# A transformer step on one core: mixed rows held in SBUF, expert gate and up matrices in 8 KB runs, three kept blocks, pair rows added by GpSimd

**Profiler page.** One profiled execution on the slowest core, in us unless ns is written; L12 is line 12 of the kernel. 1 busy time (PEld: TensorE's weight loads), 2 busy tenths in 40 slices (PEclk: granted clock), 3 DMA queues, 4 the chain that ended last, 5 costly groups with the idle time before them and its releaser, 6 DMA issues. The chain is left out here.

```text
span 1067.3 us, 13966 instructions
## 1 busy us (share of the span) xinstructions
PE 999.7 (94%) x5099; PEld 603.9 (57%) x5099; DVE 568.4 (53%) x1313; ACT 228.8 (21%) x453; POOL 207.8 (19%) x271
## 2 busy tenths in 40 slices
PE   4999999999999999999999999999989999985867
PEld 2567776876655555666665666555555555543422
DVE  4577758043788678777769342246544222322217
ACT  4120001000345454444421000121211111100103
POOL 2350000010692001111111511121121333331100
PEclk9999999999999999999999999999999999987989
DMA  9851210340543342232222831661999999999996
GB/s 322 285 165 55 79 46 34 96 141 6 174 137 121 119 156 82 79 119 79 80 79 80 309 94 40 230 185 64 381 401 374 408 408 408 406 406 406 404 370 269
DMA packets 102820, 216.07 MB, mean 202 GB/s; under 512 B 8630, under 2 KB 64372, under 8 KB 102624
## 3 DMA queue, kind: packets, MB, share of 16 engines
q1 hardware_dynamic: 90000, 187.06, 48.7%
q0 software_dynamic: 11936, 25.45, 7.0%
q10 hardware_dynamic: 816, 2.66, 0.6%
HBM read 203.71 MB, written 23.02 MB: 212 GB/s over the span
## 5 line engine op out<-in xcount | busy, mean ns | idle before, releaser
L2101 PE MATMUL pair<-hT_region,ring_region 128*128 128x512 f32 x192 | 98.3, 594 | 0.0
L995 POOL TENSOR_TENSOR dft_region<-dft_region,padded_region 128x640 f32<-128x640 f32 x24 | 38.5, 1603 | 300.0 <-DVE padded_region L1615 300.0
L2108 PE MATMUL pair<-hT_region,ring_region 128*128 128x320 f32 x336 | 94.8, 435 | 0.1
L2108 PEld LDWEIGHTS pair<-hT_region,ring_region 128*128 128x128 f32 x336 | 62.9, 190 | 29.2 <-issue 3.9
L1994 DVE TENSOR_TENSOR mixer_region<-pair,mixer_region 128x128 f32<-128x128 f32 x32 | 9.3, 291 | 131.2 <-ACT mixer_region L1279 83.1
L2153 PE MATMUL pair<-ring_region,dft_region 128*128 128x512 f32 x160 | 73.1, 607 | 2.4 <-issue 2.3
L1015 POOL DMA_INDIRECT moe_pairs<-padded_region,bias_region x30 | 30.8, 1025 | 162.6 <-DVE padded_region L2008 155.2
L2100 PEld LDWEIGHTS pair<-hT_region,ring_region 128*128 128x128 f32 x192 | 35.4, 190 | 46.4 <-issue 42.7
L1693 DVE SCALAR_TENSOR_TENSOR ring_region<-ring_region,scT 128x256 f32<-128x256 f32 x112 | 56.4, 503 | 0.0
L1693 DVE SCALAR_TENSOR_TENSOR hyena_region<-ring_region,scT,hyena_region 128x256 f32<-128x256 f32 x112 | 56.0, 500 | 0.0
L1279 ACT ACTIVATE mixer_region<-pair 128x128 f32<-128x128 f32 x32 | 8.9, 278 | 203.9 <-PE pair L2484 130.8
(11 more groups left out here) (511 smaller groups left out, 1921.7 us busy)
## 6 DMA issues: line engine op xcount, KB each, us to landing
ring_region<-in_w_ada SPq DMA_DIRECT2D x24, 1024.0 KB, 7.9
ring_region<-in_w_gate SPq DMA_DIRECT2D x16, 1024.0 KB, 5.6
ring_region<-in_w_in SPq DMA_DIRECT2D x13, 1024.0 KB, 5.4
ring_region<-in_w_e_gate SPq DMA_DIRECT2D x11, 1024.0 KB
ring_region<-in_w_e_up SPq DMA_DIRECT2D x11, 1024.0 KB
ring_region<-in_w_e_down SPq DMA_DIRECT2D x20, 512.0 KB
qkv_region<-in_w_e_down SPq DMA_DIRECT2D x17, 512.0 KB
hT_region<-in_w_e_gate SPq DMA_DIRECT2D x6, 1024.0 KB
```

The source lines that it names most:

```text
L995: pool.tensor_tensor(merged[:, dj, :], merged[:, dj, :], gtmp, ALU.add).then_inc(merged_add, 1)
L2101: return mm(ps_[0:m, W0 + TC:1024], lhsT, rhs[:, TC:T], start=start, stop=stop)
L2108: ins = mm(out, weights[:, kt, :], columns[:, kt, :], start=(kt == 0), stop=(kt == KD // 2 - 1))
```

**Old kernel.**

| what | value |
|---|---|
| time, median of 3 | 1069.61 us |
| the profiled execution: its time / span | 1068.91 us / 1067.3 us |
| TensorE busy, granted clock (mean) | 999.7 us (94%), 0.983 |
| VectorE, ScalarE, GpSimd busy | 568.4, 228.8, 207.8 us |
| DMA over the span | 216.07 MB, mean 202 GB/s |
| first product of the expert stage | 794.0 us |
| last weighed block done / last row store issued after | 1041.2 us / 1064.2 us |

**Task.**

```python
x = x + g1[:, None] * mix                       # the "mixed rows", 640 x 1024
h2 = rmsnorm(x, norm_ffn) * (1 + sc2) + sh2
# top-1 group of 4, top-2 experts of its 8: two (row, expert) pairs for each row
for g in range(4):                              # 32 experts, D_FF = 256
    a = einsum('td,edf->tef', h2, w_e_gate[g])  # w_e_gate, w_e_up: (32, 1024, 256), 1 MB for each expert
    b = einsum('td,edf->tef', h2, w_e_up[g])
    y = y + einsum('tef,efd->td', silu(a) * b * combine[:, g, :, None], w_e_down[g])   # (32, 256, 1024), 1 MB
x = x + g2[:, None] * y
out = rmsnorm(x, norm_final)
```

**Modification.**

- `x1` is no longer written to and read from HBM. Set 4 takes the place of the upper half of the modulation rows, set 5 the lower half and other free places; its down matrix's second half is in two pieces (`apart_halves`), so that set counts 48 on its semaphore.
- The gate and up matrices are read as `(p k) f -> p (k f)`: partition p takes rows 8p to 8p+7, one run of 8 KB, where before it took two runs of 4 KB. The rows of h2 are written in the permuted order that goes with it, in two halves.
- KEPT goes from 2 to 3 and BUFS (row and result buffers of the blocks) from 4 to 3; the one-hots are made during the last three blocks.
- In the tail GpSimd adds the two pair rows of a tile (`add_pairs`), VectorE adds `x1` to the sum, and TensorE makes only the one-hot products of the kept blocks, in four pairs of PSUM banks in turn. `norm_final` is loaded by SyncE behind the pair rows, not by GpSimd at the start of the expert stage.
- The gates of the second residual are copied to their places (`gates_kept`) before the further lists, without waiting for the last h2 row.

The core of the diff:

```diff
-KEPT = 2
+KEPT = 3
...
-                 (RQ[:, 4 * T:4 * T + 4096], RQ[:, 4 * T + 4096:12 * T], RD[:, 4096:5120]),
-                 (RH[:, 4096:8192], RH[:, 1024:2048], RY[:, 2816:3840])]
+                 (RH[:, 4096:8192], RD[:, 4096:5120], RY[:, 2816:3840]),
+                 (RH[:, 0:4096], RP[:, 5312 - D:5312], None)]
...
-        BUFS = 4
+        BUFS = 3
...
-            wg = I["w_e_gate"].rearrange("l g e (h p k) f -> (l g e) p h (k f)", h=2, p=P)
-            wu = I["w_e_up"].rearrange("l g e (h p k) f -> (l g e) p h (k f)", h=2, p=P)
+            wg = I["w_e_gate"].rearrange("l g e (p k) f -> (l g e) p (k f)", p=P)
+            wu = I["w_e_up"].rearrange("l g e (p k) f -> (l g e) p (k f)", p=P)
...
             sp.wait_ge(ids_ready, 1)
-            sp.wait_ge(x1_out, 16 * NT)
             load_expert(expert_at(EARLY), EARLY)
             e = expert_at(EARLY + 1)
+            load_down(e, EARLY + 1, wd_full[EARLY + 1])
+            sp.wait_ge(gates_kept, 1)
             load_up(e, EARLY + 1, w_full[EARLY + 1])
-            sp.wait_ge(gates_kept, 1)
-            load_down(e, EARLY + 1, wd_full[EARLY + 1])
...
             for t in range(NT):
                 load_pairs(t)
-                sp.dma_start(x1[:, t, :], x1_d[P * t:P * (t + 1), :]).then_inc(fin_in[t], 16)
+            sp.wait_ge(gu_full, END[max(pos for pos in range(EXPERTS) if pos % SETS == 4)] + 1)
+            sp.dma_start(fin_n, I["norm_final"].partition_broadcast(P)).then_inc(nfin_in, 16)
...
+            def add_pairs(loaded_rows):
+                for t in range(NT):
+                    pool.wait_ge(fin_in[t], loaded_rows)
+                    pool.tensor_tensor(fin_d[t][:, 0, :], fin_d[t][:, 0, :], fin_d[t][:, 1, :], ALU.add
+                                       ).then_inc(pairs_added, 1)
+
+            add_pairs(32)
...
-                    if k0:
-                        act.dma_start(x1_d[P * t:P * (t + 1), :], x1[:, t, :]).then_inc(x1_out, 16)
...
             dve.wait_ge(nfin_in, 16)
+            def add_residual(t):
+                dve.wait_ge(pairs_added, t + 1)
+                tt(fin_d[t][:, 0, :], fin_d[t][:, 0, :], x1[:, t, :], ALU.add).then_inc(fin_sum, 1)
+
+            add_residual(0)
             for n in range(NT + 1):
+                if n + 1 < NT:
+                    add_residual(n + 1)
                 if n < NT:
-                    dve.wait_ge(fin_in[n], 48)
-                    tt(x1[:, n, :], x1[:, n, :], fin_d[n][:, 1, :], ALU.add).then_inc(fin_sum, 1)
                     dve.wait_ge(fin_sum, n + 1)
                     dve.wait_ge(tail_full, n + 1)
-                    tt(x1[:, n, :], pair_ps[n % 2][:, :], x1[:, n, :], ALU.add).then_inc(fin_sq, 1)
+                    tt(x1[:, n, :], pair_ps[n % 4][:, :], fin_d[n][:, 0, :], ALU.add).then_inc(fin_sq, 1)
...
+            freed = [(xT_free, NBLK), (gu_free, NBLK), (ht_free, NBLK), (dn_free, NBLK), (fin_sq, 1)]
             for t in range(NT):
-                pe.wait_ge(fin_in[t], 48)
-                if t >= 2:
-                    pe.wait_ge(fin_sq, t - 1)
-                halves = [pair_ps[t % 2][:, HD2 * h:HD2 * (h + 1)] for h in range(2)]
-                for h in range(2):
-                    mm(halves[h], ident, fin_d[t][:, 0, HD2 * h:HD2 * (h + 1)], start=True, stop=False)
-                if t == 0:
-                    pe.wait_ge(dn_free, NBLK)
+                pe.wait_ge(*freed[t])
+                halves = [pair_ps[t % 4][:, HD2 * h:HD2 * (h + 1)] for h in range(2)]
                 for i in range(KEPT):
+                    pe.wait_ge(hot_ready, i + 1)
+                    pe.wait_ge(dn_free, NBLK - KEPT + i + 1)
                     for h in range(2):
                         rows = slice(CAP * h, CAP * (h + 1))
-                        ins = mm(halves[h], hot[i][t][rows], yg[(NBLK - KEPT + i) % BUFS][rows, :], start=False,
+                        ins = mm(halves[h], hot[i][t][rows], yg[(NBLK - KEPT + i) % BUFS][rows, :], start=(i == 0),
                                  stop=(i == KEPT - 1))
                 ins.then_inc(tail_full, 1)
```

More of the change, by code:

```diff
@@ L457, in build @@
         junk = RY[:, 2 * D:3 * D]
-        pwb = ctx.enter_context(nc.sbuf_tensor("pool_w_blocks", [P, 2, P], F32))
+        gate_rows = sb("gate_rows", HD2)[:, :]
+        pwb = gate_rows[:, 0:2 * P].rearrange("p (j m) -> p j m", j=2)
         wA = small[:, 0:5]
@@ L477, in build @@
         selA, selB = sel[:, 0], sel[:, 1]
-        posb = take(160).rearrange("p (t n) -> p t n", t=NT)
         gx = [take(20).rearrange("p (t g) -> p t g", t=NT) for _ in range(3)]
@@ L499, in build @@
         ssq_first, ssq_part = small[:, 55:60], small[:, 60:65]
-        idxT = RB[0:EXPERTS, 1056:1568]
+        idxT = RY[0:EXPERTS, 2304:2816]
         idx_row, idx_less = RB[:, 448:448 + COLUMNS], RB[:, 528:528 + COLUMNS]
@@ L520, in build @@
         early_narrow = RB[0:EXPERTS, 805:806]
-        fin_n = RH[:, 2 * D:3 * D]
-        mod_latent, mod_more = RH[:, 3 * D:3 * D + HD2], RH[:, 3 * D + HD2:4 * D]
-        mod_of = [RH[:, HD2 * i:HD2 * (i + 1)] for i in range(2)]
+        fin_n = RH[:, 4096:4096 + D]
         signed = take(2 * NT)
         ROWCOLS = COLUMNS
-        wsize, wprompt = take(ROWCOLS + 1), take(ROWCOLS + 1)
+        wsize, wprompt = RP[:, 0:ROWCOLS + 1], RP[:, 80:80 + ROWCOLS + 1]
         wfurther = take(1)
         tok, tok_second, tok_in = take(KEPT), take(KEPT), take(KEPT * NT).rearrange("p (t i) -> p t i", i=KEPT)
-        assert b0 <= 1920
-        hot = [[RQ[:, 2048 + P * t:2048 + P * (t + 1)] for t in range(4)] + [RP[:, 8 * T:8 * T + P]],
-               [RH[:, 8192 + P * t:8192 + P * (t + 1)] for t in range(4)] + [RB[:, 128:256]]]
+        MOE = 1728
+        assert b0 <= MOE
+        hot = [[RD[:, 2048 + P * (NT * i + t):2048 + P * (NT * i + t + 1)] for t in range(NT)] for i in range(KEPT)]
         held = RR[:, RING * SLOTF:(RING + HELD) * SLOTF]
@@ L600, in build @@
         weight_d = nc.dram_tensor("slot_weights", [EXPERTS * LIST, 1], F32, kind="Internal").ap()
-        x1_d = nc.dram_tensor("mixed_rows", [T, D], F32, kind="Internal").ap()
         list_d = nc.dram_tensor("slot_lists", [EXPERTS * LIST, 1], F32, kind="Internal").ap()
@@ L673, in build, with second @@
                  (RD[:, 0:4096], RR[:, 6144:7168], RR[:, 7168:8192]),
-                 (RQ[:, 4 * T:4 * T + 4096], RQ[:, 4 * T + 4096:12 * T], RD[:, 4096:5120]),
-                 (RH[:, 4096:8192], RH[:, 1024:2048], RY[:, 2816:3840])]
-        wsets = [(ab.rearrange("p (g h x) -> p g h x", g=2, h=2),
+                 (RH[:, 4096:8192], RD[:, 4096:5120], RY[:, 2816:3840]),
+                 (RH[:, 0:4096], RP[:, 5312 - D:5312], None)]
+        wsets = [(ab.rearrange("p (g x) -> p g x", g=2),
                   ab.rearrange("p (g k f) -> p k g f", g=2, k=KD), c) for ab, *c in wsets]
         SETS = len(wsets)
-        BUFS = 4
+        APART = SETS - 1
+        apart_halves = [RQ[:, 2048:2560], RH[:, 8192:8192 + HD2]]
+        DOWN = [48 if s == APART else 32 for s in range(SETS)]
+        def second(s, f, half):
+            if s == APART and f == 1:
+                return apart_halves[half]
+            return wsets[s][2][f][:, HD2 * half:HD2 * (half + 1)]
+        BUFS = 3
         USES = [len(range(u, NBLK, BUFS)) for u in range(BUFS)]
@@ L683, in build @@
         xg = [RY[:, HD2 * i:HD2 * (i + 1)] for i in range(BUFS)]
-        sil, hid, hidT = ([RY[:, 2 * D + P * (2 * n + i):2 * D + P * (2 * n + i + 1)] for i in range(2)]
+        sil, hid, hidT = ([RY[:, 1536 + P * (2 * n + i):1536 + P * (2 * n + i + 1)] for i in range(2)]
                           for n in range(3))
-        xgT = [RP[:, 1920 + HD2 * i:1920 + HD2 * (i + 1)].rearrange("p (k h b) -> p k h b", k=4, h=2)
+        mod_of = RY[:, 2304:2816].rearrange("p (i d) -> p i d", i=2)
+        xgT = [RP[:, MOE + HD2 * i:MOE + HD2 * (i + 1)].rearrange("p (k h b) -> p k h b", k=4, h=2)
                for i in range(2)]
-        yg = [RP[:, 3 * D + HD2 * i:3 * D + HD2 * (i + 1)] for i in range(BUFS)]
+        yg = [RP[:, MOE + D + HD2 * i:MOE + D + HD2 * (i + 1)] for i in range(BUFS)]
         w_full = [sem(f"expert_weights{i}") for i in range(SETS)]
@@ L703, in build @@
         flags_counted, further_turned = sem("further_counted"), sem("further_listed")
-        FC_PS, FL_PS = pair_ps[2][:, 2 * P:3 * P], pair_ps[2][:, HD2 + 2 * P:HD2 + 3 * P]
+        FC_PS, FL_PS = pair_ps[2][:, P:2 * P], pair_ps[2][:, HD2 + P:HD2 + 2 * P]
+        mod_latent = RB[:, 1056:1568].rearrange("p (i d) -> p i d", i=2)
+        mod_more = gate_rows.rearrange("p (i d) -> p i d", i=2)
         ov_idx_in, ov_idx_ready = sem("further_idx_in"), sem("further_idx_ready")
@@ L721, in build @@
         wout_read = sem("output_weights_read")
-        x1_out, gates_kept = sem("mixed_rows_out"), sem("gate_rows_kept")
+        gates_kept, pairs_added = sem("gate_rows_kept"), sem("pair_rows_added")
         lead_chosen, lead_ready = sem("early_experts_chosen"), sem("early_expert_ids_ready")
```

(93 more changed lines are left out.)

**Effect.** New time over old: 1.0051, so slower.

The changed kernel takes 1075.08 us (median of 8 runs, 1071.23 to 1076.68) against 1068.86 us before (8 runs): the ratio is 1.0051, 95% interval 1.004 to 1.0062. It is half a per cent slower where 0.8% faster was forecast. The profiled execution took 1071.23 us (span 1069.6 us), the fastest of the eight; a second trace, of a run of 1077.34 us, comes with the experiments.

What follows compares the result with a forecast made beforehand. The prediction took the DMA engines to bound the kernel from about 750 us to the tail, then a separate tail chain. Savings of 4 + 3 + 2.6 - 1 = 8.6 us gave 1061 us, between 1055 and 1067.

Steps and rivals of the forecast that it cites:

- GpSimd's adds: In the tail: about 2.6 us a tile, following the landings of the pair rows and staying ahead of VectorE.
- The load of `norm_final`: In the tail: the final norm's row lands behind the pair rows and may hold VectorE's start by 1 us.
- the long runs: Weight stream: 8 KB for 4 KB on 64 of 96 MB, estimated 3 to 6 us or nothing, counted as 3.
- the writes of the mixed rows: Weight stream: three of five writes issued while the engines filled up, 1.6 MB, 4 us at 407 GB/s saved.
- DMA share near 1: From about 750 us to the tail: DMA engines bind, share 1.03 at 407 GB/s between 880 and 900 us.
- The tail's own length: VectorE's tail: two residual adds ahead, TensorE no longer pacing, about 20 us in place of 22.6, 2.6 us less.
- The forecast's way to slower: Three buffers: gathers and scatters collide, TensorE waits half a microsecond in 32 blocks, 16 us, about 1077 us; slower: 0.08.

**Why the prediction was wrong.**

The prediction said 1061 us, 8.6 us less; the kernel takes about 5.5 us more (ratio 1.0051). The main cause is the tail, where two faults of the change stand one behind the other and cost about 10 us together: with `norm_final` loaded ahead of the pair rows and GpSimd's adds left out, the ratio falls from 1.0046 to 0.9951, which is 10.2 us. That kernel leaves the second pair row out of the sum, so it shows what the adds cost, not what they would cost on another engine. The traces say the same: from the first product of the last block to the end of the span it is 35.6 us before, 41.5 and 41.6 us in two traces of the changed kernel, and 32.3 us with both edits.

**The load of `norm_final`: priced at 1 us, measured at 5.** The forecast let the row land just behind the pair rows and hold VectorE's start by 1 us. It does land 1.2 us behind them, at 1046.24 us; the step that failed is what VectorE's start was held against. To start, VectorE needs the last block, weighed at 1041.29 us, and the pair rows of the first tile, which GpSimd began to add at 1035.09 us. The pair rows of the last tile land at about 1045.0 us, and a row behind them costs the whole distance. In both traces of the changed kernel VectorE stood 5.0 us for it, with all else at hand; moved ahead of the pair rows it brings 4.1 us by itself. Bytes say nothing of this: 0.5 MB at 400 GB/s is 1.3 us, yet the row took 15.0 us from issue to landing, and the 0.5 MB of pair rows issued just ahead of it 14.9 us. The last transfers run out slowly: the DMA share falls from 0.65 to 0.33 and 0.04 in the three stretches of 4 us from 1036 us on, and why it does is open. The trace of before had a warning: its last load of mixed rows, 512 KB too, took 15.0 us from issue to landing.

**GpSimd's adds: their own length right, their effect on VectorE not in the sum.** "GpSimd's adds follow the landings and stay ahead of VectorE" came true in order: an add took 2.35 us alone, near the 2.6 forecast. But while GpSimd adds, VectorE's operations on SBUF stretch: the five one-hots of the last kept block from 1.06 to 3.15 us, the gate row that the last block is weighed with from 0.74 to 2.60, two residual adds from 2.36 to 5.33 in the kernel with `norm_final` moved ahead, where they met the adds in full. With the adds left out, on top of `norm_final` ahead, the kernel took 6.1 us less (ratio 1.0008 to 0.9951). It is not memory traffic as such: the operations beside the same adds that take an operand from PSUM kept their length, 0.75 us for the weighing and 1.21 us for the sum of kept rows. The Trainium skill, page "SBUF — State Buffer", section "SBUF: two separate sides", says that VectorE and GpSimd share a pair of SBUF ports, held by one operation at a time, which concerns VectorE's operations with two SBUF inputs and those in its two-port modes. The trace agrees in which operations stretched (2.60 us for 0.74 with three tensors in SBUF, none with one in PSUM).

**Why taking away one alone shows little.** With the adds alone left out, the last block was weighed 3.7 us sooner after its first product and VectorE waited 8.67 us for `norm_final` in place of 4.97: 0.9 us gained. A wait that ends last hides what lies ahead of it.

**The stream: the long runs right, the mixed rows wrong.** The runs of 8 KB were estimated at 3 us; put back to 4 KB, with both edits of the tail in, they cost 4.7 us. From the first product of the first block to that of the last the traces show 237.7 us before, 239.0 us in that kernel, and 233.9 to 235.5 us in the five traces with runs of 8 KB. That the estimate came near is in part luck: the 322 GB/s that it was drawn from is the mean of a slice that begins without transfers, and from 13 to 26 us the same short runs moved 349 GB/s.

The 4 us for the writes of the mixed rows did not show. They were counted as three of five in the stream of weights, but they were issued at 700.4, 717.5, 738.6, 756.1 and 770.6 us, and the first weights at 745.05 us: two of them, 1.05 MB or 2.6 us at 407 GB/s. And the time that these left stayed idle. The loads of weights wait there for earlier work of TensorE and VectorE (12.0 and 10.4 us before, 11.9 and 11.8 us after), and so were issued at the same moments before and after (763.17 and 763.06 us, 782.57 and 782.54 us), while the DMA share from 740 to 780 us fell from 0.87 to 0.81, 2.4 us of 40. The forecast took "DMA share near 1" for a stream that always has the next transfer ready, and at this point the next one waits. This follows from the traces; no run put the writes back alone.

**The tail's own length: right.** About 20 us was forecast for 22.6; it was 20.3 us in the changed kernel, and 19.3 us with both edits, as GpSimd's adds stretch the first two residual adds by 1 us.

**What was not in the forecast at all.** TensorE's granted clock falls to the lower of its two levels ahead of the first block, while TensorE works on the router's last products and on products that only keep it busy: from about 784 to 788 us in the first trace of the changed kernel, from about 782 to 793 us in the second. The first block starts at 794.2 us in the one and 798.6 us in the other, and of the 6.0 us of span between them 4.3 are already there. The three kernels with one or both edits of the tail and runs of 8 KB have the long fall too, and their first block starts at 796.8 to 797.2 us. The kernel before, which starts at 794.0 us, has such a fall behind 794 us, and so has the kernel with both edits and runs of 4 KB. In the eight runs of the changed kernel the mean granted clock was 0.982 and 0.983 at 1071.2 and 1071.8 us, and 0.975 to 0.981 at 1073.9 to 1076.7 us. Whether the change moves the fall, or meets it by chance, stays open.

The forecast's way to slower, late gathers with three buffers at about 1077 us, is near the measured time by luck alone. TensorE waited 5.1 us in nine places for gathers, before 1.5 us in one, at a DMA share of 1.02; in the kernel with both edits and runs of 4 KB, which has the same three buffers, it waited 1.9 us in one place.

In a sum, by ratios of about 1069 us: long runs -4.7, the tail's own length -3.3 (22.6 to 19.3 us), `norm_final` +4.1, GpSimd's adds +6.1 behind it; these make +2.2 of the 5.5 us. The rest, about 3 us, no run shows by itself; it lies ahead of the last block, and the late first block, 2.7 to 4.5 us in four of the five traces with runs of 8 KB, is of that size. So the last block began at 1028.1 us in one trace and at 1031.6 to 1034.0 us in these four, against 1031.7 us before: what came off the stream mostly did not bring it forward.

**What to carry to other kernels.**

A small load at the end of the queue is priced by the moment at which it lands, not by its bytes: the rows of microseconds to landing of the loads ahead of it show that moment. It is issued where a slot is free, not where it comes last. Before work goes to GpSimd, see which of VectorE's operations run beside it: those whose tensors all lie in SBUF paid for it here, and on the path that sets the end they pay in full. When two waits stand one behind the other, take both away in one run as well as each alone, for one alone shows little.

**What the runs showed of the hardware.**

Gate and up matrices in runs of 8 KB per partition came at 414 GB/s where runs of 4 KB came at 407, at a full DMA share. A load that spreads one row of 4 KB over 128 partitions took 15.0 us to land behind the pair rows, where the load of pair rows just ahead of it took 14.9 us; ahead of the pair rows it took 15.0 to 16.0 us, and 9.6 us in the kernel before, issued at 701.8 us. VectorE's operations whose tensors all lie in SBUF took 1.9 to 3.7 times as long where they ran beside GpSimd's adds, and GpSimd's add itself, four in a row, 2.9 us each in place of 2.35 when VectorE worked beside it without a pause.
